# Gate products computed 512 tokens wide, once a group, in a two-layer attention and expert kernel

## The edit

A gate step is now one block of 128 output columns for all 512 tokens of the group, in eight products with a moving operand of 512 columns (before: two blocks of 128 columns for 256 tokens, in sixteen products of 256). There are 24 steps a group still. They are dealt as 8, 7 and 5 to phases 0, 1 and 2, and the last 4 come first in phase 3, ahead of the merge; phase 4 has none, and its section work is placed on the first 0.6 of the phase in place of 0.95. The gate weights are loaded once a group, 24 items of 512 KB in place of 48, each a half of the rows of 256 columns: four runs of 1 KB in a partition (before: one run of 4 KB). All gates of a group must be copied out of PSUM before the first `tanh` of its section 0. In phase 0 odd steps use PSUM bank 5; all others use bank 6. The constants of the cost model that places the expert steps change with it (1.64 for 1.72 a gate part, `SPREAD` 0.9 for 0.8), and a floor on expert steps is tied to the first `match` in place of gate step 20.

```diff
-HALF_GATES = GATES // 2
+GATE_SHARE = (0, 8, 15, 20)
...
-    first = [("tanh", 0, b, 0.0) for b in (2, 1, 0)] + [("gate", 0, (HALF_GATES, part), 0.0) for part in range(PARTS)]
-    first += gate_steps(HALF_GATES + 1) + [("merge", 0, k, 1.5) for k in range(12)] + section_outs(0) + gate_steps(HALF_GATES + 2)
-    second = [("norm", 0, 1, 0.0)] + gate_steps(HALF_GATES + 3)
+    first = sum([gate_steps(p) for p in range(GATE_SHARE[3], GATES)], []) + [("tanh", 0, b, 0.0) for b in (2, 1, 0)]
+    first += [("merge", 0, k, 1.5) for k in range(12)] + section_outs(0)
+    second = [("norm", 0, 1, 0.0)]
...
-    return first, second + sum([gate_steps(p) for p in range(HALF_GATES + 4, GATES)], [])
+    return first, second
...
-    share = [0, 5, 9, 12]
+    share = GATE_SHARE
...
-            streams.append((0.0, early_section()[phase - 3], 0.95))
+            streams.append((0.0, early_section()[phase - 3], 0.95 if phase == 3 else 0.6))
...
-            if kind == "gate" and a == (GATES - 4, 0) and 0 < g < NG - 1:
+            if kind == "match" and (s, a) == (0, 0) and 0 < g < NG - 1:
                 nxt = max(nxt, SECTION_STEPS * (NS * g - 1) + 19)
...
-SPREAD, ROUTED, ROW_US = .8, [], 1.9
+SPREAD, ROUTED, ROW_US = .9, [], 1.9
...
-            return bank(1 if p > HALF_GATES + 3 and p % 2 == 1 else 6)
+            return bank(5 if p < GATE_SHARE[1] and p % 2 == 1 else 6)
...
-                    m, part = item[2] // PARTS % 6, item[2] % PARTS
-                    src = w_merge[layer, 3 * (m % 2) + m // 2][:, SLOT * part:SLOT * (part + 1)]
+                    m, h = item[2] // 2, item[2] % 2
+                    view = quarter(view, 256)
+                    src = chunks(w_merge[layer, 3 * (m % 4 // 2) + 2 - m // 4], 256 * (m % 2), 256 * (m % 2 + 1), 512, h)
...
-                        w = (arrived if p % 2 == 0 else held)("gate", g, PARTS * (p // 2) + part)
+                        w = (arrived if p % 2 == 0 and part % 2 == 0 else held)("gate", g, 2 * (p // 2) + part // 2)
                         for c in range(2):
-                            for n in range(2):
-                                kc, lo = 2 * part + c, 512 * c + 256 * (p % 2) + P * n
-                                mm = pe.matmul(gate_bank(p)[:, SW * n:SW * (n + 1)], w[:, lo:lo + P],
-                                               xT[:, kc, SW * (p // HALF_GATES):SW * (p // HALF_GATES + 1)],
-                                               start=(kc == 0 and n == 0), stop=(kc == KC - 1), skip_group_check=True)
+                            kc = 2 * part + c
+                            mm = pe.matmul(gate_bank(p), quarter(w, 256)[:, kc % 4, P * (p % 2):P * (p % 2 + 1)], xT[:, kc, :],
+                                           start=(kc == 0), stop=(kc == KC - 1))
...
-                        act.wait_ge(gate_copied, GATES * g + (HALF_GATES if s_ == 0 else GATES))
+                        act.wait_ge(gate_copied, GATES * (g + 1))
```

More of the change, by code:

```diff
@@ L284, in ring_order @@
         if g < NG:
-            out += [("v", g, h) for h in range(2)] + [("a0", g, h) for h in range(2)] + [("gate", g, n) for n in GATES_FIRST]
+            out += [("v", g, h) for h in range(2)] + [("a0", g, h) for h in range(2)] + [("gate", g, n) for n in range(GATES)]
             out += [("br", 2 * g, b) for b in (2, 1, 0)] + [("o", 2 * g, n) for n in range(8)]
-            out += [("gate", g, n) for n in GATES_NEXT] + [("q", 2 * g, n) for n in range(8)] + [("k", 2 * g)]
-            out += [("gate", g, n) for n in GATES_LAST]
+            out += [("q", 2 * g, n) for n in range(8)] + [("k", 2 * g)]
     return out
-GATES_FIRST, GATES_NEXT, GATES_LAST = range(0, 28), range(28, 32), range(32, 2 * GATES)
 RING_ORDER = ring_order()
@@ L347, in cost @@
         return (1.72, 0.7 if a[1] == 3 else 0.0)
-    return {"gate": (1.72, 0.0), "hturn": (1.5, 0.0), "proj": (1.72, 0.0), "vals": (3.3, 0.0), "squeeze": (3.0, 0.3), "zc": (0.5, 1.2), "weigh": (0.0, 1.2 if i < 4 else 4.0), "turn_c": (0.5, 0.0),
+    return {"gate": (1.64, 0.0), "hturn": (1.5, 0.0), "proj": (1.72, 0.0), "vals": (3.3, 0.0), "squeeze": (3.0, 0.3), "zc": (0.5, 1.2), "weigh": (0.0, 1.2 if i < 4 else 4.0), "turn_c": (0.5, 0.0),
             "chosen": (0.3, 0.8), "log_sum": (0.0, 0.9), "shift": (0.3, 1.5), "cmp": (0.3, 0.0), "keys": (w, 0.0),
@@ L688, in used @@
                     sp.wait_ge(out_done, 2 * ST * n + ST)
+                elif kind == "gate":
+                    m, h = item[2] // 2, item[2] % 2
+                    if h == 0:
+                        sp.wait_ge(gate_part, GATES // 2 * n + m + 1)
+                    else:
+                        sp.wait_ge(gate_done, GATES * n + 2 * m + 2)
                 else:
                     m, part = item[2] // PARTS, item[2] % PARTS
-                    parts_done, done, twos = {"gate": (gate_part, gate_done, GATES // 2), "o": (out_part, out_done, 2),
-                                              "q": (query_part, query_done, 2)}[kind]
+                    parts_done, done = {"o": (out_part, out_done), "q": (query_part, query_done)}[kind]
                     if part < PARTS - 1:
-                        sp.wait_ge(parts_done, (PARTS - 1) * (twos * n + m) + part + 1)
+                        sp.wait_ge(parts_done, (PARTS - 1) * (2 * n + m) + part + 1)
                     else:
-                        sp.wait_ge(done, 2 * (twos * n + m) + 2)
+                        sp.wait_ge(done, 2 * (2 * n + m) + 2)
             def chunks(w, lo, hi, width, h=None):
@@ L803, in _ @@
                 sec = NS * g
-                for n in GATES_FIRST:
+                for n in range(GATES):
                     load("gate", g, n)
@@ L813, in _ @@
                     load("o", sec, n)
-                for n in GATES_NEXT:
-                    load("gate", g, n)
                 for n in range(8):
@@ L818, in _ @@
                 load("k", sec)
[L819 to L829, removed]
+                used(("q", sec, 7))
+                used(("k", sec))
+                if g + 1 < NG:
+                    head_rows(g + 1, 0)
+                    head_rows(g + 1, 1)
+                sp.wait_ge(idx_ready, GT * g + ST)
+                load("oh", sec + 1, 0)
                 if g + 1 < DEPTH:
@@ L891, in section @@
                         pe.wait_ge(oT_copied, GT * g + ST * (s_ + 1))
-                        pe.wait_ge(gate_copied, GATES * g + (HALF_GATES + 2 if s_ == 0 else GATES))
+                        pe.wait_ge(gate_copied, GATES * (g + 1))
                     if a >= deep:
@@ L1064, in _ @@
                                 pe.wait_ge(scores_copied, 2 * GT * g)
[L1065 to L1070, removed]
-                        w = (arrived if p % 2 == 0 else held)("gate", g, PARTS * (p // 2) + part)
-                        for c in range(2):
-                            for n in range(2):
-                                kc, lo = 2 * part + c, 512 * c + 256 * (p % 2) + P * n
-                                mm = pe.matmul(gate_bank(p)[:, SW * n:SW * (n + 1)], w[:, lo:lo + P],
-                                               xT[:, kc, SW * (p // HALF_GATES):SW * (p // HALF_GATES + 1)],
-                                               start=(kc == 0 and n == 0), stop=(kc == KC - 1), skip_group_check=True)
-                        if part < PARTS - 1 and p % 2 == 1:
+                            elif p >= 2:
+                                pe.wait_ge(gate_copied, k - (p < GATE_SHARE[1]))
+                        w = (arrived if p % 2 == 0 and part % 2 == 0 else held)("gate", g, 2 * (p // 2) + part // 2)
+                        for c in range(2):
+                            kc = 2 * part + c
+                            mm = pe.matmul(gate_bank(p), quarter(w, 256)[:, kc % 4, P * (p % 2):P * (p % 2 + 1)], xT[:, kc, :],
+                                           start=(kc == 0), stop=(kc == KC - 1))
+                        if part == 1 and p % 2 == 1:
                             mm.then_inc(gate_part, 1)
@@ L1168, in _ @@
                             pe.wait_ge(q_spread, T + 1)
+                            pe.wait_ge(gate_copied, GATES * g + GATE_SHARE[1])
                         pe.matmul(bank(4 + M % 2), k_sb[:, P * (i - a):P * (i - a + 1)],
@@ L1387, in _ @@
                             act.wait_ge(gate_done, GATES * g + p + 1)
-                            if p == HALF_GATES:
+                            if p == 0:
                                 act.wait_ge(idx_ready, GT * g)
-                            b, kc = p % HALF_GATES // 4, 2 * (p % 4)
-                            nc.scalar.copy(G[:, b, p // HALF_GATES, SW * kc:SW * (kc + 2)], gate_bank(p)).then_inc(gate_copied, 1)
+                            b, kc = 2 - p // KC, p % KC
+                            nc.scalar.copy(G[:, b, :, SW * kc:SW * (kc + 1)],
+                                           gate_bank(p).rearrange("p (s n) -> p s n", s=NS)).then_inc(gate_copied, 1)
                     elif kind == "zc":
```

## The computation

```python
(..., merge_g) = jnp.split(x @ w_in, split_points, axis=-1)      # merge_g: 3 * 1024 columns
g = jax.nn.sigmoid(merge_g).reshape(B, S, N_BRANCHES, D)
mix = g[:, :, 0] * (o_sb @ w_br_sb) + g[:, :, 1] * (o_nsa @ w_br_nsa) + g[:, :, 2] * (o_moba @ w_br_moba)
x = layer_norm(DEEPNORM_ALPHA * x + mix @ w_out, ln1_g, ln1_b)
return layer_norm(DEEPNORM_ALPHA * x + peer_ffn(x, ...), ln2_g, ln2_b)
# peer_ffn, per block: q = x @ w_q; top 8 of 8 x 8 candidates in 4 heads give idx and the weights g
act = jax.nn.gelu(jnp.einsum('thkd,td->thk', u_tab[idx], xb))
return jnp.einsum('thk,thkd->td', (g * act), v_tab[idx])
```

## The kernel as it stood

| What | Value |
|---|---|
| Time, median of 3 runs | 2768.85 us (2768.7 to 2770.24) |
| Span of the profiled execution | 2808.1 us |
| PE busy | 2448.5 us (87%) |
| VectorE (DVE) busy | 1943.9 us (69%) |
| ScalarE (ACT) busy | 786.4 us (28%) |
| GpSimd (POOL) busy | 1234.4 us (44%) |
| Mean granted TensorE clock | 0.933 of full speed |
| Gathers (q0) | 536.94 MB, 52.5% of 16 DMA engines' span |
| Other loads (q1) | 225.70 MB in 73,120 packets, 22.3% |
| Chain of waits, by engine | PE 57%, DVE 16%, DMA 9%, issue 8%, POOL 7%, ACT 3% |

### Profiler output for the unedited kernel

The page is one execution under the profiler, slowest core; times in us unless marked ns, Lnnn a source line. Parts: engine busy times, 40 slices in busy tenths (PEclk is TensorE's granted clock), DMA queues, the critical chain, the costliest instruction groups (busy, mean ns, idle before and its releaser), DMA issues.

```text
span 2808.1 us, 30205 instructions
## 1 busy us (share of the span) xinstructions
PE 2448.5 (87%) x10636; PEld 1478.8 (53%) x10636; DVE 1943.9 (69%) x4008; ACT 786.4 (28%) x1564; POOL 1234.4 (44%) x1028
## 2 busy tenths in 40 slices
PE   8998998999998989988999997999989999987036
PEld 4665476575545457646654465475445456653012
DVE  0123244677987887575886887588888888688875
ACT  2243222213344332311343222213344332201001
POOL 0000022344554453342653655364555354656875
PEclk9998999997989999998998998999989999999668
DMA  3323258786887787965897999787878687998998
GB/s 144 105 68 105 91 211 341 274 279 219 281 286 286 274 315 262 390 268 175 321 337 270 340 357 373 304 286 278 278 268 305 242 298 281 390 373 327 353 380 303
DMA packets 223607, 774.88 MB, mean 276 GB/s; under 512 B 23136, under 2 KB 39648, under 8 KB 218976
## 3 DMA queue, kind: packets, MB, share of 16 engines
q0 software_dynamic: 147456, 536.94, 52.5%
q1 hardware_dynamic: 73120, 225.70, 22.3%
q10 hardware_dynamic: 2880, 10.31, 0.9%
HBM read 764.47 MB, written 8.39 MB: 275 GB/s over the span
## 4 chain that ended last, share of the span: by engine, by line
PE 57%; DVE 16%; DMA 9%; issue 8%; POOL 7%; ACT 3%; another core or an unknown queue 1%; DVEq 0%; ACTq 0%; POOLq 0%; SPq 0%
PE ps L1075 16%; PE ps L915 7%; PE ps L1003 6%; DVE x L1555 6%; PE ps L1108 6%; PE ps L946 5%; DMA rows<-in_table_v,idx 4%; POOL rows L852 4%; PE ps L898 3%; PE ps L1143 3%; PE ps L1012 2%; DMA wring<-in_merge 2%; DVE rows L1540 2%; PE ps L1208 1%; PE ps L1169 1%
## 5 line engine op out<-in xcount | busy, mean ns | idle before, releaser
L852 POOL DMA_INDIRECT rows<-in_table_u,idx x460 | 555.4, 1207 | 996.1 <-DVE idx L1663 453.5
L1075 PE MATMUL ps<-xT,wring 128*128 128x256 f32 x3072 | 766.0, 399 | 47.9 <-ACT G L1391 20.8
L852 POOL DMA_INDIRECT rows<-in_table_v,idx x434 | 531.8, 1225 | 506.1 <-DVE x L1555 366.6
L1075 PEld LDWEIGHTS ps<-xT,wring 128*128 128x128 f32 x3072 | 585.0, 197 | 231.3 <-issue 85.1
L1540 DVE CUSTOM_DVE_ANT_0 rows<-rows,x 128x1024 f32<-128x1024 f32 x460 | 552.1, 1224 | 95.2 <-DMA rows<-in_table_u,idx 86.9
L1555 DVE SCALAR_TENSOR_TENSOR x<-rows,wts,x 128x1024 f32<-128x1024 f32 x414 | 531.4, 1284 | 86.2 <-DMA rows<-in_table_v,idx 55.4
L1108 PE MATMUL ps<-KA,QA 33*128 33x512 f32 (+7 forms) x576 | 255.7, 545 | 28.6 <-DVE negm L1799 17.4
L1409 ACT ACTIVATE scratch<-scratch,negm 128x640 f32<-128x640 f32 (+7 forms) x192 | 143.5, 747 | 442.7 <-DVE negm L1799 417.7
L1799 DVE CUSTOM_DVE_ANT_0 scratch<-ps,cst 128x128 f32<-128x128 f32 (+3 forms) x192 | 87.0, 455 | 139.6 <-PE ps L1108 136.7
L915 PE MATMUL ps<-wring,G 128*128 128x512 f32 x384 | 180.7, 609 | 1.7 <-DVE x L1715 1.7
L1108 PEld LDWEIGHTS ps<-KA,QA 33*128 33x128 f32 (+1 forms) x576 | 88.7, 197 | 143.4 <-issue 93.8
(11 more groups left out here) (209 smaller groups left out, 2967.4 us busy)
## 6 DMA issues: line engine op xcount, KB each, us to landing
wring<-in_merge SPq DMA_DIRECT2D x216, 512.0 KB
wring<-in_w_out_h SPq DMA_DIRECT2D x48, 512.0 KB
wring<-in_w_query SPq DMA_DIRECT2D x32, 512.0 KB
G<-in_w_query SPq DMA_DIRECT2D x12, 1024.0 KB, 14.4
G<-in_x SPq DMA_DIRECT2D x16, 512.0 KB, 8.3
G<-in_ln SPq DMA_DIRECT2D x8, 1024.0 KB, 7.6
rows<-in_table_u,idx POOLq DMA_INDIRECT x460
rows<-in_table_v,idx POOLq DMA_INDIRECT x434
```

The lines of the kernel that those rows point to most:

```text
L852: pool.indirect_dma_start(row_slot(n), None, tab_u if table == "u" else tab_v, bass.IndirectOffsetOnAxis(ap=idx[:, GT * (g % 2) + t, e:e + ...
L1075: mm = pe.matmul(gate_bank(p)[:, SW * n:SW * (n + 1)], w[:, lo:lo + P], xT[:, kc, SW * (p // HALF_GATES):SW * (p // HALF_GATES + 1)], star ...
```

## On the chip

Change in run time: +4.7%.

The changed kernel takes 2905.23 us (median; 2893.39 to 2914.77) against 2769.55 us: a ratio of 1.0472 with a 95% interval of 1.0436 to 1.0508, so it is slower by 136 us. The profiled execution of before was some 40 us longer than its timed runs (span 2808.1 us), and so the two traces, with spans of 2808.1 and 2891.5 us, show a smaller difference than the times do.

What follows compares the result with a forecast made beforehand. The prediction took TensorE to bound the kernel where the gates run, with VectorE and the DMA engines close behind. It summed 2769 - 25 (width) - 23 (loads) + 15 (place) = 2736 us, range 2690 to 2785 us.

Steps and rivals of the forecast that it cites:

- the charge for place: Gate steps leaving phase 4 for phases 0 to 3: 15 us added over the kernel for lost cover.
- the nine moved steps' work on PE: Some nine gate steps a group, about 62 us of PE, leave phase 4 for phases 0 to 3.
- The rows of the last gates: Profile lines for phase 4's last gates: PE busy 38 to 40 of 40 us at full clock, read as TensorE-bound.
- Width: Gate products: one 512-column instruction for two of 256 saves 27 ns on 1,536 pairs, 41 us, 25 us counted.
- The loads: Gate weights: half the loads go, 50 MB of 775, cutting PE's 45.8 us wait for them; 23 us counted.
- The wait for ScalarE's copy: At the gates: the 55.8 us wait stays, as one bank serves most steps.
- The strongest other way: Phase 4 hardly shortens, phases 0 to 3 grow: 80 us lost against 48 won, about 2800 us; slower overall: chance 0.20.

## Review

### Why the prediction was wrong

It forecast 2736 us, and the kernel takes 2905 us, above the range's end of 2785 us.

The main cause is the place of the gates. Moving them alone, with narrow products and every weight loaded twice as before, made the kernel 163 us slower (2926.67 against 2763.79 us), more than the whole change does. All gates of a group (four tiles, in two sections of two) now precede the merge of its section 0; behind that merge come output, norm, queries and the route, which writes the list of the section's experts and so starts the gathers of their rows. From that route of the last group on, the last 256 gathers (32 of each of two tables for four tiles) are still to be made, and the traces give this tail nearly the same length whatever the gates do: 442 us before, 441 us after, 442 us with only the fourth group changed, 438 us with only the first three. In all ten traces it is 433 to 444 us but for one of 456. So the kernel ends some 440 us after that route, and the route came 84.5 us later (2450.5 against 2366.0 us) in traces that differ by 83.4 us. The timed runs differ by 136 us, as the profiled execution of before was some 40 us longer than its timed runs.

- **The step that failed was the charge for place: 15 us "for lost cover".** It was set by PE's free time in phases 0 to 3, 1 to 4 us in 40, and by the thought that phase 4 would shorten by what it lost. Place cost 163 us. The prediction asked how much time each phase would take, not which event in the phases starts the next long piece of work. The first route of each of the first three groups came 62 to 69 us later in its group, about the nine moved steps' work on PE. The prediction put this at 62 us; by the trace of before, 96 gate steps in 766.0 us, it is 72. In these groups the next group's head followed the route sooner and left 12, 5 and 33 us of the delay; in the last group nothing follows but the tail, and changing that group alone cost 77 us.
- **The rows of the last gates were misread.** Between 1080 and 1160 us of the trace before, PE was busy 38 to 40 of 40 us, and this was taken as a place where PE's work sets the time. The same lines show 340 and 392 GB/s and GpSimd busy 24 us of 40: the gates there ran while the rows of the section just routed were gathered. In the first three groups the stretch from the route to the next group's start did shorten, from 77, 80 and 52 us to 19, 22 and 18. In the last group nothing was won: behind its route PE is busy 269 of 442 us before and 214 of 441 us after, with the DMA engines busy 0.94 and 0.90 of that time.
- **The prediction left out VectorE's expert steps.** An expert step is a product on VectorE with a gathered row. Moving the gates also made the model that orders these steps deal more of the earlier sections' steps ahead of the merge: 156 of 198 in the last group with the whole change, 184 when that group alone was changed, 124 before. With that group alone changed, leaving 51 us of PE's work out of its last nine gate steps won nothing that shows (ratio 1.0277 against 1.0250, each within 0.006), and dealing 48 of the expert steps back won nothing (1.0240); both together brought it to 1.0072. From the start of the group the route came after 700 us, 695 us, 694 us and, with both, 654 us; before it was 638. Two nearly full engines hold the route, and either alone is enough to keep it late. With PE's work left out alone, part of the saving also went into a lower granted clock, 0.89 against 0.94 up to the route; how much was not separated.
- **Width was right in its direction and half its size.** It was put at 41 us of busy time, 25 on the path; the gate line's busy time fell by 20 us, from 766.0 to 746.0 us. **The loads** were put at 23 us, from 45.8 us of waits for weights that were read as PE's. Of these only 19.6 us are idle time of PE, and 26.3 us are of the weight loads, which overlap the products. They are gone from the gate line. **The wait for ScalarE's copy** was to stay at 55.8 us; it grew to 109.9 us, PE's own part of it from 20.8 to 37.2 us. Width and loads together were to bring 48 us; the difference between place alone and the whole change, 1.0607 against 1.0472, is 37 us (27 us by the medians), which also holds a small change of the model's constants. Both terms were too large, but neither turns the sign.
- **The strongest other way was close in kind but too small.** It foresaw phases 0 to 3 growing while phase 4 is held by routing and gathers, with a third of 62 us a group lost, 2800 us. In the last group the whole delay of the route, 62 us in the trace, is lost.

The changed constants are not the cause: with those of before the changed kernel takes 2961.41 us, 56 us more. A lower granted clock does not make the route late in the two traces: up to the last group's first route its mean is 0.95 of full speed (2.4 GHz) before and 0.95 after. It is lower behind that route, 0.75 against 0.84, where PE has less to do and the time is the same. Over the whole kernel its mean is 0.933 before and 0.921 after in the profiled runs. In timed runs of before it is 0.936 to 0.951, and there it cannot be split into stretches.

The Trainium skill, "Perfetto Trace Analysis", section "Optimization Strategies", advises to keep the Matmul engine as highly used as possible. Over the whole kernel the trace agrees: PE is busy 87% of the span before and 84% in the slower kernel. In a single stretch it misleads here: from 2400 to 2440 us of the trace after, PE is busy 40.00 of 40 us while 67 GB/s are moved and GpSimd starts no gather, as the route is still to come.

### What to carry to other kernels

Ask of each stretch which event in it starts the next long piece of work, and keep out of its way what that event does not need, even if this means loading weights twice: here section 1's gates were not needed for section 0's route. A stretch in which the matmul engine is full can be cover for gathers; behind the last route, taking 56 us of its work out won nothing. When relieving one suspect changes little, relieve the second as well before dropping either.

### What the runs showed of the hardware

Loads in runs of 1 KB cost little more here than those of 4 KB. The queue of loads took 22.3% of 16 engines' span of 2808.1 us for 225.70 MB before, 44.4 us of one engine a MB, and 17.5% of 2891.5 us for 175.36 MB after, 46.2 us a MB, though packets rose from 73,120 to 96,160. The Trainium skill, "DMA: Bandwidth & Descriptors", section "Specifications", puts the smallest transfer for line rate at 512 B; the trace agrees, with 4% more time a MB for a queue in which the gate items' runs went from 4 KB to 1 KB. By packets of this queue in the trace of after, one of 1 KB took 50.5 ns on the mean and one of 4 KB 185.3 ns, 46.3 a KB: 9% more a byte.

Twice the columns a product won 20 us of 766.0: a narrow instruction took 249 ns of busy time, a wide one 746.0/1536 = 486 ns, for twice the work. The prediction took 471 ns for it, from another line with products of 512 columns.
